# Conditioned decoder block on 8 cores: own rows projected from bf16 x, normalised own rows made by GpSimd during the latent attention, halo load inside the ordered part

**Profiler page.** How to read it: one execution, slowest core, us unless ns; L and a number is a source line. 1 busy time by engine, 2 the same in 40 slices (tenths; PEclk the granted TensorE clock), 3 DMA queues, 4 the chain that set the end, 5 groups by cost and what they waited for, 6 DMA issues and landing times.

```text
span 1474.7 us, 20343 instructions; the slowest of 8 cores (1467.6 to 1474.7 us)
## 1 busy us (share of the span) xinstructions
PE 1305.7 (89%) x6994; PEld 588.0 (40%) x6994; DVE 691.0 (47%) x906; ACT 684.4 (46%) x941; POOL 122.5 (8%) x133
## 2 busy tenths in 40 slices
PE   0558689997986967999999999999999999999996
PEld 0323244443442423423244444444444444444443
DVE  3475756677567424332332222266443443444356
ACT  1358668985973944493942222244302302302333
POOL 3000010000000110100013332100000000000000
PEclk9977889998996988999999999999999999999999
DMA  9943081110111173502035252339303213100014
GB/s 163 203 109 115 0 136 29 30 30 1 29 30 15 14 72 30 47 5 21 6 115 50 27 50 35 52 120 154 54 16 58 37 22 58 29 1 1 0 58 171
DMA packets 93987, 80.87 MB, mean 55 GB/s; under 512 B 44720, under 2 KB 76512, under 8 KB 93792
## 3 DMA queue, kind: packets, MB, share of 16 engines
q0 software_dynamic: 78112, 49.98, 25.7%
q1 hardware_dynamic: 15776, 29.60, 6.1%
HBM read 118.76 MB, written 8.41 MB: 86 GB/s over the span
## 4 chain that ended last, share of the span: by engine, by line
PE 80%; ACT 5%; DVE 5%; DMA 4%; issue 3%; POOL 1%; another core or an unknown queue 1%; ACTq 0%; DVEq 0%; POOLq 0%
PE psb L452 80%; ACT arena L457 5%; DMA arena<-xs 4%; DVE arena L461 3%; DVE arena L477 2%; DVE arena L473 1%; POOL arena L275 1%; DVE arena L1067 0%; ACT L457 0%; ACTq L314 0%; DVEq L314 0%; POOL arena L461 0%; DVE arena L466 0%; POOLq L314 0%
## 5 line engine op out<-in xcount | busy, mean ns | idle before, releaser
L452 PE MATMUL psb<-arena 128*128 128x512 bf16 (+9 forms) x6994 | 1305.7, 347 | 157.8 <-DVE arena L477 27.4
L452 PEld LDWEIGHTS psb<-arena 128*128 128x128 bf16 (+4 forms) x6994 | 588.0, 100 | 875.2 <-issue 362.3
L457 ACT ACTIVATE arena<-psb 128x1024 bf16<-128x1024 f32 (+4 forms) x469 | 364.0, 827 | 137.4 <-PE psb L452 134.1
L457 ACT ACTIVATE arena<-psb,arena 128x512 f32<-128x512 f32 x220 | 150.9, 687 | 468.4 <-PE psb L452 399.7
L461 DVE TENSOR_TENSOR arena<-psb,arena 128x512 f32<-128x512 f32 (+4 forms) x224 | 145.3, 660 | 266.5 <-ACT arena L457 177.9
L461 DVE TENSOR_TENSOR arena<-arena 128x512 bf16<-128x512 f32 (+4 forms) x216 | 154.8, 729 | 189.4 <-ACT arena L457 152.2
L457 ACT ACTIVATE arena<-arena 128x512 bf16<-128x512 f32 (+6 forms) x244 | 169.5, 714 | 140.2 <-DVE arena L473 69.6
L473 DVE SCALAR_TENSOR_TENSOR arena<-psb,arena 128x512 f32<-128x512 f32 (+1 forms) x168 | 126.1, 750 | 139.0 <-PE psb L452 138.3
L477 DVE CAST arena<-psb 64x512 bf16<-64x512 f32 (+2 forms) x140 | 93.9, 674 | 100.6 <-PE psb L452 97.0
L1067 DVE RECIPROCAL arena<-psb 64x512 f32<-64x512 f32 x28 | 93.9, 3354 | 56.4 <-PE psb L452 55.8
L473 DVE SCALAR_TENSOR_TENSOR arena<-arena 128x512 bf16<-128x512 f32 (+5 forms) x86 | 66.3, 775 | 4.6 <-ACT arena L457 2.4
(11 more groups left out here) (14 smaller groups left out, 21.5 us busy)
## 6 DMA issues: line engine op xcount, KB each, us to landing
arena<-xo SPq DMA_DIRECT2D x8, 2048.0 KB, 9.7
arena<-w_ff POOLq DMA_DIRECT2D x16, 1024.0 KB, 10.7
arena<-ada_w POOLq DMA_DIRECT2D x12, 1024.0 KB, 14.8
out<-arena SPq DMA_DIRECT2D x16, 512.0 KB, 2.9
arena<-xs POOLq DMA_DIRECT2D x4, 1024.0 KB, 51.5
arena<-win POOLq DMA_DIRECT2D x16, 256.0 KB, 5.4
arena<-win POOLq DMA_DIRECT2D x2, 1024.0 KB, 10.6
arena<-xs POOLq DMA_DIRECT2D x8, 256.0 KB, 11.3
```

Source lines behind the costliest of these rows:

```text
L452: S.op("pe", lambda e: e.matmul(out, lhsT=lhsT, rhs=rhs, start=start, stop=stop), reads=R, writes=Wr, sig=sig, cost=cost_of("pe", out, lhsT))
L457: S.op("act", lambda e: e.activation(out=out, in_=in_, func=func, **kw), reads=R, writes=Wr, cost=cost_of("act", out))
```

**Old kernel.**

| what | value |
|---|---|
| time, median of 3 runs (lowest to highest) | 1479.63 us (1477.26 to 1479.68) |
| the profiled execution, time and span | 1476.28 us, 1474.7 us |
| spans of the 8 cores | 1467.6 to 1474.7 us |
| TensorE matmul busy (PE) | 1305.7 us, 89% |
| VectorE (DVE) and ScalarE (ACT) busy | 691.0 us (47%) and 684.4 us (46%) |
| GpSimd (POOL) busy | 122.5 us, 8% |
| chain that ended last | PE 80%, ACT 5%, DVE 5%, DMA 4% |

**Computes.**

```python
h = modulate(rmsnorm(x, ln_mix_g), sh1, sc1)        # x*rstd*g*(1+sc1) + sh1
q_lat, kv_lat, k_rope, q_s, k_s, v_s, gl_a, gl_b = split(h @ w_in)   # 256, 128, 32, 1024, 128, 128, 1024, 1024
y_mla = mla_attention(q_lat, kv_lat, k_rope, pos)   # rmsnorm of both latents, 8 heads, causal over 4,096
y_swa = swa_attention(q_s, k_s, v_s, sinks, rel_bias)  # window of 128, so the block before ("halo") is read too
x = x + ga1 * ((sig(gl_a + b) * (y_mla @ w_o_mla) + sig(gl_b + b) * (y_swa @ w_o_swa)) @ w_o)
u = square(relu(modulate(rmsnorm(x, ln_mlp_g), sh2, sc2) @ w_ff1))
x = x + ga2 * (u @ w_ff2)
return rmsnorm(x, ln_final_g)
```

**Change tried.** Own and other groups go through one function, alternating, both from bf16 x with scaled weights (`wx`, now 480 columns wide, with the bias terms in `bvk`). The x groups pass through four buffers of bf16, loaded by the GpSimd queue; the f32 loads of own rows in the front and `own_mul` and `own_aff` are gone. The reciprocal norm of own rows is kept (`rown`). `ho` is made in 16 steps by GpSimd while the latent attention runs, from a second read of x. For room, the attention's probabilities have three buffers instead of four and the reciprocals one instead of two. The issue of the `xh` load moves behind `S.capture()`.

```diff
-        oth_load(0)
...
-        def own_mul(g, kcs):
-            for kc in kcs:
-                xb = xow[g % 2][:, kc, :]
-                tt("dve", xb, xb, rstd2[g % 2], ALU.mult, [("xst2", g % 2), ("rstd2", g % 2)],
-                   [("xst2", g % 2, kc)])
-
-        def own_aff(g, kcs):
-            for kc in kcs:
-                act(ho[:, kc, 512 * g:512 * g + 512], xow[g % 2][:, kc, :], AF.Identity,
...
+        NXB = 4
+        seq = [(own, g) for g in range(4) for own in (True, False)]
+        def x_load(i):
+            own, g = seq[i]
+            src = xo_d if own else xs_d
+            S.dma("pool", xbs[i % NXB], src.rearrange("(kc p) n -> p kc n", p=128)[:, :, 512 * g:512 * g + 512],
+                  ("xst", i % NXB), writes=[("xst", i % NXB)])
...
         for kc in range(8):
-            ts("dve", wkvx[:, kc, :], wkvxf[:, kc, :], gm1[:, kc:kc + 1], None, ALU.mult, None,
-               ["wkvxf", "mod"], ["wkvx"])
+            ts("dve", wx[:, kc, :], wkvxf[:, kc, :], gm1[:, kc:kc + 1], None, ALU.mult, None,
+               ["wkvxf", "gm1"], [("wx", kc)])
...
+        def x_group(i):
+            own, g = seq[i]
...
+            for kc in range(8):
+                mm(PS(0)[:, :], ones_bf, sq[:, kc, :], kc == 0, kc == 7, ...)
...
+            rstd_of(r, rkey, 0, D)
...
+            banks = (3, 4, 1, 2) if own else (5, 6)
+            for pb, (col, c0, M) in zip(banks, (blk_of[2], blk_of[3], blk_of[0], blk_of[1])):
+                for kc in range(8):
+                    mm(PS(pb)[0:M, :], wx[:, kc, c0:c0 + M], xb[:, kc, :], kc == 0, kc == 7, [("wx", kc), xk], [("ps", pb)])
+            if i + NXB < 8:
+                x_load(i + NXB)
+            kb, rb = banks[:2]
...
+            tt("dve", K_["tkv"], PS(kb)[:, :], r, ALU.mult, [("ps", kb), rkey], [("tkv", s_)])
+            if own:
+                for mc in range(2):
+                    tt("dve", tq[mc], PS(1 + mc)[:, :], r, ALU.mult, [("ps", 1 + mc), rkey], [("tq", mc)])
+            tt("dve", K_["t12"][0:96, :], PS(rb)[0:96, :], r[0:96, :], ALU.mult, [("ps", rb), rkey], [("t12", s_)])
+            act(K_["sqk"], K_["tkv"], AF.Square, [("tkv", s_), "bvk"], [("sqk", s_)], bias=bvk[:, 2:3])
+            mm(PS(7)[:, :], ones_bf, K_["sqk"], True, True, [("sqk", s_), "ones_bf"], [("ps", 7)])
+            rstd_of(K_["rk"], ("rk", s_), 7, 128)
...
+            k_build(0, G, kb, ("act", "act") if own else ("act", "dve"))
...
+            v_build(0, G, rb, "act")
+            if own:
+                qn_build(0, g, 1, ("act", "dve"))
+                qr_build(0, g, 2)
+        for i in range(8):
+            x_group(i)
         S.arrange()
+        def ho_step(n):
+            kc, hc = n // 2, n % 2
...
+            tt("pool", xb, xb, rown[:, cs], ALU.mult, [xk, ("rown", 2 * hc), ("rown", 2 * hc + 1)], [xk])
+            ts("pool", ho[:, kc, cs], xb, gm1[:, kc:kc + 1], sh1[:, kc:kc + 1], ALU.mult, ALU.add,
+               [xk, "gm1", ("mod", 0), ("mod", 1)], [("ho", 2 * hc, kc), ("ho", 2 * hc + 1, kc)])
+            if n + 2 < 16:
+                ho_load(n + 2)
...
-            pi = k % 4
+            pi = k % NP
...
+                if first and c in (1, 3):
+                    ho_step(2 * h + c // 2)
                 mla_front(k)
...
-        for kc in range(8):
-            S.dma("pool", xh[:, kc, :, :], xs_d[128 * kc:128 * kc + 128, :].rearrange(
-                "p (q a b) -> p q a b", a=2, b=128)[:, :, 0, :], "xh", writes=["xh"], group=True)
...
         S.capture()
+        for kc in range(8):
+            S.dma("pool", xh[:, kc, :, :], xs_d[128 * kc:128 * kc + 128, :].rearrange(
+                "p (q a b) -> p q a b", a=2, b=128)[:, :, 0, :], "xh", writes=["xh"], group=True)
         qs_project(0)
```

More of the change, by code:

```diff
@@ L533, in build_program, with kc_src @@
         S.dma("sp", gains, gains_d, "c2", writes=["gains"])
+        def kc_src(w, c0, c1):
+            return w.rearrange("(kc p) n -> p kc n", p=128)[:, :, c0:c1]
+        KVC = 224
+        QC = 256
+        o_wf = A.alloc(8 * (KVC + QC) * 4, 0, 0, "wkvxf")
+        wkvxf = V(o_wf, F32, 8 * (KVC + QC), [8, KVC + QC])
+        S.dma("sp", wkvxf, kc_src(win_d, 0, QC + KVC), "wkvx", writes=["wkvxf"])
         S.dma("sp", hv, hv_d, "c4", writes=["hv"])
@@ L536, in build_program @@
         S.dma("sp", eoh[0:32, :], eoh_d, "c6", writes=["eoh"])
-        def kc_src(w, c0, c1):
-            return w.rearrange("(kc p) n -> p kc n", p=128)[:, :, c0:c1]
-        KVC = 224
[L542 to L547, removed]
         for gg in range(2):
@@ L558, in build_program @@
         memset("pool", epst, EPS, ["epst"])
[L560 to L565, removed]
-        oth_load(0)
[L568 to L577, removed]
+        NXB = 4
+        o_xst = A.alloc(NXB * 8 * 512 * 2, 0, 1, "xst")
+        xbs = [V(o_xst + i * 8 * 512 * 2, BF16, 8 * 512, [8, 512]) for i in range(NXB)]
+        seq = [(own, g) for g in range(4) for own in (True, False)]
[4 more added lines that the diff above has]
+                  ("xst", i % NXB), writes=[("xst", i % NXB)])
+        for i in range(NXB):
+            x_load(i)
         S.dma("pool", ident_bf, ident_d, "c9", writes=["ident"])
@@ L582, in build_program @@
         S.dma("pool", antiI, antiI_d, "c7", writes=["antiI"])
[L584 to L589, removed]
         act(scT, cT, AF.Silu, ["cT"], ["scT"])
@@ L599, in ada_mm @@
             tt("dve", modT[:, 4 * i:4 * i + 4], PS(7)[:, 4 * i:4 * i + 4], adab[:, 4 * i:4 * i + 4], ALU.add,
-               [("ps", 7), "adab"], ["mod" if i < 4 else "mod2"])
+               [("ps", 7), "adab"], [("mod", i) if i < 4 else "mod2"])
         o_tabO = A.alloc(T * 4, 0, 3, "tabO")
@@ L635, in build_program @@
                           writes=[("tabX", col)], group=True)
-        own_load(0, [("xst", 1)])
-        own_load(1, [("xst", 3)])
-        o_bt = A.alloc(384 * 4, 0, 1, "wtab")
+        o_wuf = A.alloc(1024 * 4 + 2 * 1024 * 4, 0, 1, "wukvf wuqf")
+        wukvf = V(o_wuf, F32, 1024)
+        wuqf = V(o_wuf + 4096, F32, 2 * 1024, [2, 1024])
+        S.dma("sp", wukvf, wukv_d, "wukv", reads=[("xst", 0)], writes=["wukvf"])
+        S.dma("sp", wuqf, wuq_d.rearrange("(kc p) n -> p kc n", p=128), "wuq", writes=["wuqf"])
+        o_wu = A.alloc(2 * 1024 * 2 + 1024 * 2, 0, 3, "wuq wukv")
+        wuq = V(o_wu, BF16, 2 * 1024, [2, 1024])
+        wukv = V(o_wu + 2 * 1024 * 2, BF16, 1024)
+        o_bt = A.alloc(384 * 4, 0, 0, "wtab")
         wtab = V(o_bt, F32, 384)
@@ L643, in build_program @@
             ada_mm(i, ada0[i], ("ada0", i))
+        MODS = [("mod", i) for i in range(4)]
         memset("pool", wtab[0:16, :], NEG * 8.0, ["wtab"])
@@ L647, in build_program @@
         act(esink, esink, AF.Exp, ["esink"], ["esink"])
[L648 to L651, removed]
+        stt(gm1, modT[:, 8:16], 1.0, g1T, ALU.add, ALU.mult, [("mod", 2), ("mod", 3), "gains"], ["gm1"])
+        bvk = cons(F32, 4)
+        blk_of = ((0, 0, 128), (1, 128, 128), (2, 256, 128), (3, 384, 96))
+        for (col, c0, M) in blk_of:
             for kc in range(8):
                 mm(PS(6)[0:M, col:col + 1], wkvxf[:, kc, c0:c0 + M], sh1[:, kc:kc + 1], kc == 0, kc == 7,
-                   ["wkvxf", "mod"], [("ps", 6)])
+                   ["wkvxf", ("mod", 0), ("mod", 1)], [("ps", 6)])
             cp("dve", bvk[0:M, col:col + 1], PS(6)[0:M, col:col + 1], [("ps", 6)], ["bvk"])
[L656 to L659, removed]
+        o_wx = A.alloc(8 * (KVC + QC) * 2, 0, 1, "wx")
+        wx = V(o_wx, BF16, 8 * (KVC + QC), [8, KVC + QC])
         for kc in range(8):
-            ts("dve", wkvx[:, kc, :], wkvxf[:, kc, :], gm1[:, kc:kc + 1], None, ALU.mult, None,
-               ["wkvxf", "mod"], ["wkvx"])
-        cp("pool", wkvb, wkvxf, ["wkvxf"], ["wkvb"])
+            ts("dve", wx[:, kc, :], wkvxf[:, kc, :], gm1[:, kc:kc + 1], None, ALU.mult, None,
+               ["wkvxf", "gm1"], [("wx", kc)])
+        ts("dve", wukv, wukvf, gkvT[:, 0:1], None, ALU.mult, None, ["wukvf", "small"], ["wukv"])
+        for kc in range(2):
+            ts("dve", wuq[:, kc, :], wuqf[:, kc, :], gqT[:, kc:kc + 1], None, ALU.mult, None, ["wuqf", "small"], ["wuq"])
         o_kvn = A.alloc(S_LEN * 2, 1, 3, "kvn")
@@ L669, in build_program @@
         o_sq1 = A.alloc(2 * 8 * 512 * 2, 0, 1, "sq1")
-        o_rs1 = A.alloc(2 * 512 * 4, 0, 1, "rstd1")
+        o_rs1 = A.alloc(512 * 4, 0, 1, "rstd1")
         sq1 = [V(o_sq1 + i * 8192, BF16, 8 * 512, [8, 512]) for i in range(2)]
-        rstd1 = [V(o_rs1 + i * 2048, F32, 512) for i in range(2)]
-        o_kt = A.alloc(2 * (1024 + 5 * 2048), 1, 1, "sqk rk tkv t12 kt1 kt2")
+        rstd1 = V(o_rs1, F32, 512)
+        o_rown = A.alloc(T * 4, 0, 3, "rown")
+        rown = V(o_rown, F32, T)
+        o_kt = A.alloc(2 * (1024 + 3 * 2048), 1, 1, "sqk rk tkv t12")
         kts = [{} for _ in range(2)]
         for i in range(2):
-            o_ = o_kt + i * (1024 + 5 * 2048)
+            o_ = o_kt + i * (1024 + 3 * 2048)
             kts[i]["sqk"] = V(o_, BF16, 512)
```

(184 more changed lines are left out.)

**Predicted.** The prediction took TensorE to set the end in most of the kernel, with gains only where it idles or is clocked lower. Its terms, 25 + 18 - 4 = 39 us, took 1479.6 to about 1441 us, range 1418 to 1463.

**Outcome.** Faster: a run takes 2.6% less time than it did.

The change made the kernel faster: the median went from 1479.63 to 1441.04 us, a ratio of 0.9742 with a 95% interval of 0.9713 to 0.9770. All ratios here are to the kernel before, timed beside the kernel in question on the same chip; executions in which one die ran at a lower clock count in the medians but are left out of the ratios. The profiled execution took 1440.23 us, with a span of 1438.7 us, 36.0 us less than before.

A forecast was written before the change was run, and what follows sets the result against it.

The forecast's parts named there:

- The front, 25 us forecast: In the front, projections of own rows no longer wait for the norm, TensorE is busier and better clocked: 25 us shorter.
- The gap behind the attention, 18 us forecast: Behind the latent attention, projections that need no halo go first and fill most of TensorE's idle gap: 18 us gained.
- The attention, 4 us lost forecast: In the latent attention, GpSimd's 16 steps stay off the path unless they slow VectorE: 4 us lost allowed.
- The way to the other side: Front stays at 125 us, GpSimd stretches VectorE's attention work, 25 us, against 18 gained at halo: 1487 us; slower 0.05.

**Why the prediction came out right in the sum and wrong in its terms.**

The main cause of the outcome is that the own rows' normalisation left the path ahead of their projections. With its 32 products and 32 activations put back there, the kernel took 1467.9 us instead of 1441.0, which is some 27 of the 38.6 us gained, and the first reciprocal of the attention came at 235.6 us instead of 207.2 (240.1 before the change). With the same work put back where nobody waits for it, the kernel took 1454.0 us. So some 11 of these 28 us are the time of VectorE and ScalarE, and some 18 us the wait of TensorE, with what follows from it (12 and 16 by the medians of the eight cores).

**The front, 25 us forecast.** The mechanism was right (own rows no longer wait for the norm, so TensorE is busier and better clocked) and the size too small: 32.9 us to the first reciprocal. I had also misread the stretch: I took the 125 us from 80 to 205 us as that of all eight groups, but in the trace the first group's matmuls start at 49.3 us, and the squares of all four groups of other rows start before 80. In the changed kernel the first group's matmuls start at 55.6 us, so nothing of the gain comes from an earlier start. The front itself ends 38.5 us earlier by the first weight load behind it (186.4 to 147.9 us), and some of that went into a new wait of TensorE, 5.2 us, for the modulation weights that this load brings. I had taken some 45 us of work out and 11 in on two engines that were not full. Two more terms I did not size, the second not even named. TensorE's clock: a 128x512 matmul of the front took 395 ns on average instead of 472, 14 us over some 190 of them, at a mean granted clock of 0.92 (75 to 148 us) instead of 0.79 (80 to 186 us); 76 of them ran at the lower level of 1.2 GHz before, at 612 ns, and 13 after, and the rest took 380 ns in both kernels. And the alternating order of own and other groups: with the old order put back alone the kernel took 1455.0 us, and the first reciprocal came 12.6 us later. These terms overlap and can't be added.

**The gap behind the attention, 18 us forecast.** This step failed: "the projections that need no halo go first and fill that gap". They did go first, for 21 us, and still the stretch from the last reciprocal of the attention to the end of the third previous-block step took 76.4 us, against 75.9 before. Three things stood against it. The schedule reckoned with the halo blocks some 14 us after their load's first issue and it took 26.5, so VectorE waited 12.2 us for them with its later work behind, and TensorE stood still for 13. The load also landed 31.5 us after the start of the last reciprocal instead of 24.9: the new memory plan put the bias table over the attention's keys, and its loads then went out just ahead of the halo's and were still landing beside them (read from the traces, not tried). And behind the landing lies a chain of four halo groups of over 8 us each on VectorE and ScalarE: on all eight cores of the changed kernel the stretch ends 44.1 to 45.5 us after the load lands, and in the kernel before 50.7 to 51.9. So what the filled gap was worth is some 6.5 us and not 18, and on the slowest core the later landing took that back; over the eight cores, the stretch is 70.5 to 77.3 us, against 74.9 to 76.2 before. When the order alone was mended, TensorE's gap went, the stretch was only 2.9 us shorter, and the kernel took 1440.0 us, no different. With the load put back ahead of the ordered part alone, the stretch took 82.0 us, so the move itself is worth 5.6 us. I had read the gap as the room that is to be had, while the stretch ended with a chain that starts when the load lands. That the schedule's estimate might be short I had named as a reason why some of the gap would remain; the chain behind the landing and the loads just ahead I had put at nothing.

**The attention, 4 us lost forecast.** It lost nothing: 293.2 us between first and last reciprocal, against 295.3, and 293.3 to 295.6 in the six variants of the changed kernel, which all have GpSimd's steps. GpSimd was busy for 63.1 us from 172 to 505 us instead of 12.1, and VectorE's busy time there is 209.3 us in both kernels, with the same means for each of its groups of instructions. The Trainium skill, in "SBUF — State Buffer", section "SBUF: two separate sides", says that GpSimd and VectorE share one pair of ports that an instruction takes whole, and that a VectorE operation with two inputs in SBUF contends with a GpSimd operation that reads SBUF. This trace doesn't put that to the test: VectorE's 24 products of that kind in this stretch took 683 ns on average before and after, but none of them ran beside a GpSimd step, on any of the eight cores. Of VectorE's instructions that read PSUM here, 28 did, and they took as long as the others: 688 ns against 689 for the products, 3355 against 3354 for the reciprocals. So no loss came, and whether one would come where the two kinds of work meet stays open.

**The way to the other side** (the front stays at 125 us, and GpSimd stretches VectorE's work) did not come. Whether the shared PSUM banks made the old order of groups slower was not tried.

The sum, 39 us forecast and 38.6 measured, is right by luck, because the errors cancel: 8 us too little for the front, 6 too much lost in the attention, and 18 too much at the halo. These three stretches gave 34.5 us together; the rest of the span gave 1.5, and the medians lie 2.6 us further apart than the spans of the two profiled executions.

**What to carry to other kernels.**

When a normalisation commutes with a projection, fold the scale into the weights and apply the norm behind the projection: the gain here was mostly the matmuls' freedom to start, and less the instructions saved. An idle gap on the bounding engine is no measure of what filling it gives; follow the chain that starts when the awaited load lands, and see whether it still ends last. After any change of memory use, look at which loads now wait for an older tile's last reader, even in stages that the change does not touch.

**What was not expected of the hardware.**

TensorE's clock follows a gap closely. In the changed kernel the matmuls stop at 527.65 us and resume at 540.61 us (busy time by stretch of 5 us, columns as above; PEclk is the third from the right):

```profile
530.00:535.00 5.00, 0.00 (x0) 0.00 (x0) 2.96 (x3) 0.54 (x1) 0.00 (x0) 0.65 0.18 18
535.00:540.00 5.00, 0.00 (x0) 0.00 (x0) 0.69 (x1) 4.16 (x9) 0.00 (x0) 0.50 0.01 2
540.00:545.00 5.00, 4.39 (x34) 3.93 (x35) 2.36 (x2) 2.74 (x5) 0.00 (x0) 0.50 0.00 0
545.00:550.00 5.00, 5.00 (x54) 3.50 (x52) 2.35 (x4) 3.61 (x7) 0.00 (x0) 0.98 0.01 3
```

The granted clock falls to 0.50, which is 1.2 GHz, stays there for the first stretch of new matmuls, and is back at 0.98 of 2.4 GHz in the next. The Trainium skill, in "TensorE: Matmul & The Clock Gate", section "What's actually happening", says that the throttled clock is the default and that activity releases it; the rows of this gap agree.

GpSimd's scale-and-shift takes half the time of its product of the same size (means over 15 each in the attention, 172 to 505 us):

```profile
L461 POOL TENSOR_TENSOR arena<-arena 128x1024 f32<-128x1024 f32 x15 | 35.3, 2354 | 0.2
L469 POOL TENSOR_SCALAR arena<-arena 128x1024 bf16<-128x1024 f32 x15 | 18.0, 1198 | 2.7 <-POOL arena L461 2.7
```

So the 16 steps cost it 57 us and not the 80 that I had reckoned for both.
